# Score levels 0 to 6 of a gated recurrence computed as 64x64 squares on the two column halves of TensorE

**Profiler page.** One profiled execution on the slowest core, in us unless ns is written; L12 is line 12 of the kernel. 1 busy time (PEld: TensorE's weight loads), 2 busy tenths in 40 slices (PEclk: granted clock), 3 DMA queues, 4 the chain that ended last, 5 costly groups with the idle time before them and its releaser, 6 DMA issues.

```text
span 858.7 us, 14528 instructions
## 1 busy us (share of the span) xinstructions
PE 841.0 (98%) x4913; PEld 731.2 (85%) x4913; DVE 637.3 (74%) x1304; ACT 404.3 (47%) x667; POOL 45.2 (5%) x51
## 2 busy tenths in 40 slices
PE   6999999999999999999999999999999999999995
PEld 6888888888888888888888888888888888888884
DVE  4767786886888788688768877886875678874444
ACT  5453444536445443543454454445444555554442
POOL 5300000100100000010000001000000000000002
PEclk9999999999999999999999999999999999999998
DMA  8967657666665665666576656657565766675522
GB/s 241 279 186 174 189 147 188 173 172 170 165 180 162 165 187 157 183 159 170 165 182 167 182 156 160 190 148 194 147 187 162 221 186 187 187 281 210 192 98 99
DMA packets 270967, 153.44 MB, mean 179 GB/s; under 512 B 15241, under 2 KB 261089, under 8 KB 270305
## 3 DMA queue, kind: packets, MB, share of 16 engines
q1 hardware_dynamic: 269936, 149.17, 62.8%
q10 hardware_dynamic: 1008, 3.98, 1.2%
HBM read 151.04 MB, written 2.10 MB: 178 GB/s over the span
## 4 chain that ended last, share of the span: by engine, by line
PE 94%; DMA 2%; SPq 1%; DVE 1%; ACT 1%; POOL 0%; DVEq 0%; issue 0%; ACTq 0%
PE psum L960 51%; PE psum L962 26%; PE psum L1034 3%; PE psum L1155 3%; PE psum L1157 3%; PE psum L1156 3%; DMA raw<-in_w_in 2%; SPq L267 1%; PE psum L1020 1%; PE psum L1009 1%; PE psum L989 1%; PE psum L1047 1%; DVE w_lo L597 0%; PE psum L1039 0%; PE psum L998 0%; PE psum L1054 0%
## 5 line engine op out<-in xcount | busy, mean ns | idle before, releaser
L960 PE MATMUL psum<-act_hl,w_hi 128*128 128x512 f32 x1664 | 593.5, 400 | 0.7 <-DVE w_lo L597 0.5
L962 PE MATMUL psum<-act_hl,w_lo 128*128 128x256 f32 x1664 | 463.9, 279 | 0.0
L597 DVE TENSOR_TENSOR w_lo<-raw,w_hi 128x1024 fp32r<-128x1024 f32 x270 | 328.4, 1256 | 76.9 <-ACT w_hi L387 76.7
L960 PEld LDWEIGHTS psum<-act_hl,w_hi 128*128 128x128 f32 x1664 | 312.3, 188 | 74.4 <-DVE w_lo L597 3.5
L962 PEld LDWEIGHTS psum<-act_hl,w_lo 128*128 128x128 f32 x1664 | 313.6, 188 | 0.0
L387 ACT ACTIVATE w_hi<-raw 128x1024 fp32r<-128x1024 f32 x272 | 272.9, 1051 | 33.4 <-PE psum L1157 25.6
L398 ACT ACTIVATE part<-psum 128x256 f32<-128x256 f32 x104 | 39.7, 382 | 257.8 <-PE psum L962 257.8
L960 PE MATMUL psum<-branch_hl,w_hi 128*128 128x512 f32 x256 | 89.0, 392 | 0.0
L962 PE MATMUL psum<-branch_hl,w_lo 128*128 128x256 f32 x256 | 71.7, 280 | 0.0
L960 PEld LDWEIGHTS psum<-branch_hl,w_hi 128*128 128x128 f32 x256 | 47.9, 187 | 10.8 <-DVE branch_hl L763 0.3
L657 DVE TENSOR_TENSOR hg<-hg 128x128 f32<-128x128 f32 x224 | 51.2, 290 | 0.3
(11 more groups left out here) (124 smaller groups left out, 543.6 us busy)
## 6 DMA issues: line engine op xcount, KB each, us to landing
raw<-in_w_in SPq DMA_DIRECT2D x104, 1024.0 KB, 5.7
raw<-in_w_branch SPq DMA_DIRECT2D x16, 1024.0 KB, 6.0
raw<-in_w_out SPq DMA_DIRECT2D x16, 1024.0 KB, 5.1
bias_t<-in_na_rel_bias SPq DMA_DIRECT2D x32, 96.0 KB, 5.7
big<-in_x SPq DMA_DIRECT2D x2, 1024.0 KB, 6.3
big<-in_x ACTq DMA_DIRECT2D x2, 1024.0 KB, 6.6
out<-big SPq DMA_DIRECT2D x5, 256.0 KB, 2.7
wide<-in_norm_post_w ACTq DMA_DIRECT2D x1, 1024.0 KB, 4.6
```

The source lines that it names most:

```text
L597: nc.vector.tensor_tensor(w_lo[:, i, :], raw[:, r, 1024 * h:1024 * (h + 1)], w_hi[:, i, :].bitcast(F32), ALU.subtract).then_inc(lo_ready, 1)
L960: nc.tensor.matmul(sums[h][:, :], w_hi[:, i, w], operand[:, k, :], start=first, stop=False, skip_group_check=True)
L962: ins = nc.tensor.matmul(sums[h][:, 0:T], w_lo[:, i, w], operand[:, k, 0:T], start=False, stop=last, skip_group_check=True)
```

**Timings so far.**

| what | value |
|---|---|
| time, median of three runs | 861.99 us |
| profiled execution, its own time | 860.45 us |
| its span | 858.7 us |
| TensorE busy (matmuls) | 841.0 us, 98%, 4913 matmul records |
| TensorE weight loads | 731.2 us, 85% |
| VectorE busy | 637.3 us, 74% |
| ScalarE busy | 404.3 us, 47% |
| share of TensorE in the chain that ended last | 94% |
| score matmuls of the levels (L1034) | 256 records, mean 274 ns, 38.8 us |
| own-position term (L1039) | 32 records, mean 275 ns, 4.9 us |
| attention output (L1020), 128x64 weights | 64 records, mean 392 ns, 8.7 us |

**Computes.**

```python
h = xn @ w_in[l]                       # (256, 2048) @ (2048, 13312)
...
# S_t = diag(f_t) S_{t-1} + k_t outer v_t,  o_t = S_t^T q_t
diff = A[:, :, :, None, :] - A[:, :, None, :, :]          # A: cumulated log f
decay = jnp.exp(jnp.where(causal[:, :, None], diff, -jnp.inf))
scores = jnp.sum(qb[:, :, :, None, :] * kb[:, :, None, :, :] * decay, axis=-1)
o = jnp.einsum('bhts,bhsv->bhtv', scores, vb) + ...
...
o_b = o_fwd + o_bwd                    # the backward scan runs on flipped tokens
```

**Change tried.** Levels 0 to 6 and the own-position term go through a new function. For each 128x128 diagonal square it issues two matmuls of 64 keys by 64 queries, one writing partitions 0 to 63 of PSUM and one partitions 64 to 127: the two diagonal 64x64 squares at levels 0 to 5 and for the own-position term, the two off-diagonal ones at level 6. The other squares of the PSUM bank are not written; the masks leave them out. Level 7 stays as it was.

```diff
+            def near_scores(dst, keys, queries, across):
+
+                for i in range(2):
+                    for half in range(2):
+                        s0 = i * P + half * HEAD
+                        t0 = i * P + (1 - half) * HEAD if across else s0
+                        ins = nc.tensor.matmul(dst[half * HEAD:(half + 1) * HEAD, t0:t0 + HEAD],
+                                               keys[:, s0:s0 + HEAD], queries[:, t0:t0 + HEAD], start=True, stop=True)
+                return ins
+
             def level_scores(g, level):
 ...
-                for i in range(2):
-                    j = 1 - i if level == LEVELS - 1 else i
-                    ins = nc.tensor.matmul(dst[:, i * P:(i + 1) * P], k_dec[:, b, i * P:(i + 1) * P],
-                                           q_dec[:, b, j * P:(j + 1) * P], start=True, stop=True)
+                if level == LEVELS - 1:
+                    for i in range(2):
+                        j = 1 - i
+                        ins = nc.tensor.matmul(dst[:, i * P:(i + 1) * P], k_dec[:, b, i * P:(i + 1) * P],
+                                               q_dec[:, b, j * P:(j + 1) * P], start=True, stop=True)
+                else:
+                    ins = near_scores(dst, k_dec[:, b, :], q_dec[:, b, :], level == LEVELS - 2)
                 if level == 0:
-                    for i in range(2):
-                        c = slice(i * P, (i + 1) * P)
-                        ins = nc.tensor.matmul(dst[:, T + i * P:T + (i + 1) * P], key_s[:, c], hq[:, c],
-                                               start=True, stop=True)
+                    ins = near_scores(dst[:, T:2 * T], key_s, hq, False)
                 ins.then_inc(lvl_done, 1)
```

**Estimate beforehand.** TensorE, busy 841.0 of 858.7 us, was taken as the bound. Levels 1 to 6 (+5.3 to +15.8 us) and level 0 (-0.9 to +2.6 us) summed to +4.4 to +18.4 us, likeliest +8 us: 870 us, range 859 to 881 us.

**After the run.** The edit cost 0.83% of the run time.

The changed kernel takes 868.76 us, the median of four runs (867.45 to 869.95), against 862.02 us for the kernel before, also of four runs. The ratio is 1.0083 with a 95% interval of 1.0069 to 1.0097: slower by 5.9 to 8.4 us. TensorE's granted clock is the same in both profiles, 0.996 and 0.997 of its full 2.4 GHz.

A forecast was written before the change was run, and what follows sets the result against it.

The forecast's parts named there:

- the time follows TensorE's matmul stream almost one for one: Whole kernel: whatever a level adds to or takes from TensorE's matmul stream, 94% of the chain of waits, shows in time.
- 0.33 us are lost for entering and leaving together: Attention output's batch of eight 256-column records: halves overlap, but about 0.33 us of its 1.21 us is lost at the ends.
- a batch of eight takes between 0.22 us and, with weight loads one by one, 0.44 us: New level: 0.33 us plus four pairs of 0.055 us, 0.55 us; 0.77 us if eight weight loads go singly.
- The likeliest case: Sum over all level batches: likeliest +8 us, within +4.4 to +18.4 us.
- the batches add +4.4 to +18.4 us, likeliest +8 us: Levels 1 to 6 add +5.3 to +15.8 us; level 0 with its own-position term -0.9 to +2.6 us.
- the count of 48 lone batches: Levels 1 to 6 of eight groups: 48 batches, each paying 0.33 us for entry and exit, +5.3 to +15.8 us.
- The way to a faster kernel: If 0.33 us belongs to attention-output waits, 64 batches fall from 0.44 to 0.22 us: 14 us, to 848 us; chance 0.15.

**Why the prediction was right about the slowdown, and where its sum missed.**

The main cause of the measured outcome is a fixed price of 0.34 us that TensorE pays for each batch on column halves that stands alone between full-width matmuls, against 0.21 us of matmul time that the batch saves. Over all batches, those that do not stand alone included, this makes +4.3 us of the 9.5 us by which the two profiles differ (the times differ by 6.7 us); 3.2 us more come from a longer pitch of the projection behind the batches, whose cause stays open, and 1.7 us from a stage that the change does not touch. Three runs show the fixed price. Leaving out half of the squares left the time where it was (869.02 us against 868.76 us), and one small matmul of a single column on a half made a level of the old kernel 0.40 us longer, while one at full width with twice the weights made it 0.22 us longer.

*That the time follows TensorE's matmul stream almost one for one* was right: TensorE is busy for 98% of the span in both profiles, and with every square computed twice the batches grew by 14.9 us and the time by 15.0 us (883.71 us).

*That 0.33 us are lost for entering and leaving together*, read from the attention output's batch, was right: 0.34 us. The timeline of the changed kernel splits it into 0.09 us by which the batch starts late, 0.05 us of its first weight load, 0.09 us before the first full-width load behind it, and 0.11 us of that load, which otherwise runs under the matmul ahead. The Trainium skill, "TensorEngine Tiling (Array Packing)", section Key Properties, says that changing the tiling mode drains the array. This trace agrees: the two gaps of 0.09 us stand at the two changes, and none stands between two batches on halves that follow each other. The same section of the Trainium skill says that different tiles load weights and multiply in parallel. This trace agrees here too: eight records on two halves took 0.575 us where four on one half took 0.569 us.

*That a batch of eight takes between 0.22 us and, with weight loads one by one, 0.44 us* came out near its lower end: a pair takes 0.058 us, 0.23 us for four, and the loads of the two halves run side by side. The likeliest case gave the loads too much.

*That the batches add +4.4 to +18.4 us, likeliest +8 us* was mis-sized. They add +4.3 us, just below the range of the sum. Besides the loads, the step that failed is the count of 48 lone batches: seven of the level-6 batches stand ahead of the attention scores, which run on row halves of the array (64 of 128 rows) and start late by themselves: alone, in the first group, 0.21 us behind the projection instead of 0.12 us. With the two side by side the change won 0.06 us there instead of losing 0.13 us.

*What the prediction did not have at all* is the projection's pitch. The sixteen pairs of projection matmuls between two batches come about every 346.8 or every 353.4 ns, and behind a level on column halves that stands alone always at the longer one: behind all 41 of these where it was 16 before, and behind all eight level-0 batches where it was none, +3.2 us in the profile. So the forecast of 870 us, for 868.76 us measured, owes part of its closeness to two errors that cancelled. What sets the pitch stays open. With column halves at level 0 alone it lengthened behind all eight of those batches, which earlier had it short; a small full-width matmul behind the batch shortened it in 16 of 40 places. But behind the attention output, which also leaves column halves straight into the projection, it is short in seven of eight groups, before and after. Leaving the halves goes with the longer pitch here, but it is neither needed for it, as 16 of the 41 full-width levels had it before, nor enough.

*The way to a faster kernel*, that the 0.33 us belonged to waits of the attention output, is refuted by the small matmul on a half in the kernel before, which had none of the attention output's waits and made a level 0.40 us longer.

**What to carry to other kernels.**

Work out what a small batch saves on the array's halves before splitting it, and set it against a fixed price for entering and leaving them, here 0.34 us; a full-width batch of 0.44 us that stands alone between full-width matmuls cannot win it back even if its computing is halved. Batches on halves that follow each other pay the price once. Whether they then make a kernel faster is not shown here: at level 0, with two such batches in a row, the 0.08 us won were lost again in the projection behind. Read such costs from the distance between starts on both sides of a batch, since the busy time of the levels' matmuls fell here while the kernel became slower.

**What the runs showed of the hardware that was not expected.**

A stream of alternating matmuls with nothing waiting settled here into one of two pitches, about 346.8 or 353.4 ns a pair (2% apart) at the same granted clock (0.996 and 0.997), and kept it until another batch interrupted it. In the 256 pairs of the branch stage this was 347.9 ns in one profile and 354.3 ns in the other, 1.7 us of time without any change in those instructions. Of six more profiles, with other small batches ahead, five have the shorter pitch there and one the longer.
